# Queries and keys of two attentions turned by VectorE and device memory instead of TensorE transposes

## The diff under test

Four groups of transposes (MLA queries and keys, dilated queries and keys) leave TensorE; the rotated parts of the MLA stay there. VectorE turns each group in 32x32 blocks instead, one DMA writes it to device memory and four bring it back. The queries are then copied by ScalarE into the layout of before; the keys are read by the score matmuls as they land, in pieces of 32 columns. The copy of the rotated parts stands ahead of the gate's evacuation, and the keys of the MLA are sent out two units sooner than the default. The scan's squares go out one unit and come back two units later. Three hunks that only list the order of signals and of bank readers are left out, as is unchanged context.

```diff
@@ -189,8 +189,8 @@
           "mla cT": 64, "mla q 0": Q_AT, "mla q 1": Q_AT, "mla kv 0": KV_AT,
-          "mla kv 1": KV_AT, "ssd Y": 76, "mla qT": 85, "mla kT": 86, "mla rT": 87, "mla S 0": 89, "mla PT 0": 92,
-          "mla S 1": 93, "mla O 0": 94, "dil qT": 95, "mla PT 1": 96, "dil kT": 97, "mla O 1": 98, "dil S 0": 99,
+          "mla kv 1": KV_AT, "ssd Y": 76, "mla rT": 87, "mla S 0": 89, "mla PT 0": 92,
+          "mla S 1": 93, "mla O 0": 94, "mla PT 1": 96, "mla O 1": 98, "dil S 0": 99,
           "dil PT 0": 102, "dil S 1": 103, "dil O 0": 104, "dil PT 1": 106, "dil O 1": 108,
@@ -374,6 +373,11 @@
         SQUARES = {}
+        OUT, BACK = {"mla k": 3, "ssd y": 6}, {"mla k": 6, "dil k": 8, "ssd y": 9}
+        SQUARES["mla q"] = fold[:, :], A(3072, 1024), 79
+        SQUARES["mla k"] = A(6656, 1024), A(1024, 1024), 83
+        SQUARES["dil q"] = fold[:, :], u[:, 0, 0:1024], 90
+        SQUARES["dil k"] = u[:, 1, 0:1024], A(6656, 1024), 92
         SQUARES["ssd x"] = A(3072, 1024), A(3072, 1024), 62
@@ -405,7 +409,7 @@
         mtmp = [A(i * 512, 512, "p (t h d) -> p t h d", t=T, h=8) for i in range(4)]
-        mqT, mkT = two(A(0, 1024), 4), two(A(1024, 1024), 4)
+        mqT = two(A(0, 1024), 4)
         mrT = A(2048, 1024, "p (a b s) -> p a b s", a=2, b=2)
@@ -415,7 +419,7 @@
         dtmp = [A(5632 + i * 512, 512, "p (t h d) -> p t h d", t=T, h=4) for i in range(4)]
-        dqT, dkT = two(A(5632, 1024), 4), two(A(6656, 1024), 4)
+        dqT = two(A(5632, 1024), 4)
@@ -513,6 +517,11 @@
                 sp.wait_ge(squares_out_done[name], 16 * (l + 1))
+                if name == "mla k":
...
+                    sp.wait_ge(*reached("dve", l)("mla rope"))
+                if name == "dil k":
+                    sp.wait_ge(*reached("dve", l)("dil rope 1"))
                 away, to = squares_d[name].rearrange("(i b) (f c) -> f b i c", b=32, f=4), SQUARES[name][1]
@@ -540,9 +549,9 @@
                     for name, (_, _, at) in SQUARES.items():
-                        if n == at + 5:
+                        if n == at + OUT.get(name, 5):
                             squares_out(l, name)
-                        if n == at + 7:
+                        if n == at + BACK.get(name, 7):
                             squares_back(l, name)
@@ -867,15 +876,16 @@
-                def scores(m, i, kq, rope):
...
-                    pe.wait_ge(*act("mla rT" if rope else "dil kT"))
+                def scores(m, i, q, rope):
...
+                    pe.wait_ge(*act("mla rT" if rope else "dil qT"))
+                    pe.wait_ge(squares_in[f"{m} k"], 16 * 4 * (l + 1))
                     ps = bank()
                     parts = ((0, P, slice(0, P)), (P, P + S, slice(P, S)))
-                    q, k = kq
+                    k = SQUARES[f"{m} k"][1].rearrange("p (i h t a) -> p h t i a", i=4, h=4, t=T)
                     for r in range(2):
-                        for c0, c1, qs in parts:
-                            last = pe.matmul(ps[:, r, c0:c1], q[:, 2 * i + r, qs], k[:, 2 * i + r, 0:c1 - c0],
+                        for t, (c0, c1, qs) in enumerate(parts):
+                            last = pe.matmul(ps[:, r, c0:c1], q[:, 2 * i + r, qs], k[:, 2 * i + r, 0:t + 1],
                                              start=c0 == 0, stop=not rope and c0 == P)
@@ -906,20 +916,14 @@
-                def mla_qT():
+                def mla_rT():
                     pe.wait_ge(*dve("mla rope"))
-                    heads_T("mla qT", lambda t, h: mqk[:, t, h, 0:P])
...
-                def mla_kT():
-                    heads_T("mla kT", lambda t, h: mqk[:, t, 4 + h, 0:P])
...
-                def mla_rT():
                     rr = mrr.rearrange("p t (a b) d -> p t a (b d)", b=2)
...
                        "gla out": gla_out, "ssd cum": ssd_cum, "ssd gcol": ssd_gcol, "ssd CB": ssd_CB, "ssd Y": ssd_Y, "mla cT": mla_cT,
-                       "mla qT": mla_qT, "mla kT": mla_kT, "mla rT": mla_rT}
+                       "mla rT": mla_rT}
@@ -932,15 +936,10 @@
                             gla_level(i)
-                        elif name == "dil qT":
-                            pe.wait_ge(*dve("dil rope 1"))
-                            heads_T(name, lambda t, h: dqk[:, t, h])
-                        elif name == "dil kT":
-                            heads_T(name, lambda t, h: dqk[:, t, 4 + h])
                         elif name.startswith("mla S"):
-                            scores("mla", i, (mqT, mkT), True)
+                            scores("mla", i, mqT, True)
                         elif name.startswith("dil S"):
-                            scores("dil", i, (dqT, dkT), False)
+                            scores("dil", i, dqT, False)
                         elif name.startswith("mla PT"):
@@ -1051,6 +1050,9 @@
                         g = GATE_ORDER.index(GATE_BLOCK[b])
+                        if g == 0:
...
+                            act_.wait_ge(*me("mla qT"))
@@ -1201,9 +1203,15 @@
-                def heads_T(name, dst):
-                    act_.wait_ge(*pe(name))
-                    A_(dst, pair_of(name).rearrange("p b (k s) -> p (b k) s", k=2), ACT.Copy).then_inc(*signal("act", name))
+                def heads_T(name, to):
...
+                    act_.wait_ge(squares_in[name], 16 * 4 * (l + 1))
+                    act_.wait_ge(*dve("mla rope" if name == "mla q" else "dil rope 1"))
+                    A_(to.rearrange("p h (t i a) -> p i (h t) a", t=T, i=4), SQUARES[name][1].rearrange("p (i c a) -> p i c a", i=4, a=32), ACT.Copy).then_inc(*signal("act", name + "T"))
...
+                def mla_rT():
+                    act_.wait_ge(*pe("mla rT"))
+                    A_(mrT.rearrange("p a b s -> p (a b) s"), pair_of("mla rT").rearrange("p b (k s) -> p (b k) s", k=2), ACT.Copy).then_inc(*signal("act", "mla rT"))
@@ -1237,6 +1245,8 @@
                             yT(j)
+                    if n == slot("mla rT"):
+                        mla_rT()
                     if n in EVAC_AT:
@@ -1292,16 +1302,10 @@
                         head_sums("dil", 1)
-                    if n == slot("mla qT"):
-                        heads_T("mla qT", mqT)
-                    if n == slot("mla kT"):
-                        heads_T("mla kT", mkT)
-                    if n == slot("mla rT"):
-                        heads_T("mla rT", mrT.rearrange("p a b s -> p (a b) s"))
-                    if n == slot("dil qT"):
-                        heads_T("dil qT", dqT)
-                    if n == slot("dil kT"):
-                        heads_T("dil kT", dkT)
+                    if n == 88:
+                        heads_T("mla q", mqT)
+                    if n == 98:
+                        heads_T("dil q", dqT)
                     for m in ("mla", "dil"):
@@ -1634,8 +1638,22 @@
+                def head_squares(name):
...
+                    m, i = name[:3], "qkr".index(name[4])
...
+                    if name == "dil q":
+                        v.wait_ge(squares_out_done["mla q"], 16 * (l + 1))
+                    if name == "mla q" and l:
+                        v.wait_ge(squares_out_done["dil q"], 16 * l)
+                    v.wait_ge(*me(f"mla n {i} 1" if m == "mla" else f"dil rope {i}"))
+                    heads = (mqk if m == "mla" else dqk)[:, :, 4 * i:4 * i + 4, 0:P]
+                    turn_squares(SQUARES[name][0], heads).then_inc(*sig(f"{name} squares"))
...
                 def rope_products(name, after, x1, x2, tmp, nh, hd, step):
                     v.wait_ge(setup["act"], 1)
+                    if name == "dil rope 0":
+                        v.wait_ge(squares_out_done["mla k"], 16 * (l + 1))
                     v.wait_ge(*me(after))
@@ -1784,6 +1802,9 @@
                         ssd_y_squares()
+                    for name in ("mla q", "mla k"):
+                        if n == SQUARES[name][2]:
+                            head_squares(name)
                     if n == 83:
@@ -1797,6 +1818,9 @@
                             rope_sums(f"dil rope {i}", b[:, :, :, 0:64], b[:, :, :, 64:128], dtmp)
+                    for name in ("dil q", "dil k"):
+                        if n == SQUARES[name][2]:
+                            head_squares(name)
                     for m in ("mla", "dil"):
```

More of the change, by code:

```diff
@@ L200 @@
                "ssd cum": ("dve", "ssd row"), "ssd gcol": ("act", "ssd gcol"), "ssd CB": ("dve", "ssd CB"), "ssd Y": ("dve", "ssd yT"),
-               "mla cT": ("dve", "mla cT"), "mla qT": ("act", "mla qT"), "mla kT": ("act", "mla kT"), "mla rT": ("act", "mla rT"),
-               "dil qT": ("act", "dil qT"), "dil kT": ("act", "dil kT")}
+               "mla cT": ("dve", "mla cT"), "mla rT": ("act", "mla rT")}
 LAST_READER |= {f"gla level {n}": ("dve", f"gla merge {n}") for n in range(1, 8)}
@@ L231 @@
         "gla level 6, gla level 7, gla out, ssd cum, ssd gcol, ssd CB, "
-        "mla cT, ssd Y, mla qT, mla kT, mla rT, "
```

(11 more changed lines are left out.)

## The computation

```python
# DEPTH = 2, S = 256 tokens (T = 2 tiles of 128), D = 2048, four mixers of 512 columns
for l in range(DEPTH):
    u = rmsnorm(x, ln_g[l]) @ w_in[l]                    # 2048 x 6232
    ...
    # MLA: heads of 192 = 128 without and 64 with rotation
    q = (rmsnorm(c_q) @ w_uq).reshape(S, 4, 192)
    kv = (rmsnorm(c_kv) @ w_ukv).reshape(S, 4, 256)      # k_nope, v
    k = concat[k_nope, k_rope broadcast over heads]
    q, k = rmsnorm(q), rmsnorm(k)                        # per head
    q, k = (concat[a[..., :128], rope(a[..., 128:])] for a in (q, k))
    y_c = causal_attention(q, k, v) * silu(g_c)
    # dilated attention: four heads of 128, all rotated
    dq, dk = rope(rmsnorm(d_q)), rope(rmsnorm(d_k))
    y_d = dilated_attention(dq, dk, d_v) * silu(g_d)
    x = x + concat[y_a, y_b, y_c, y_d] @ w_out[l]        # 2048 x 2048
```

## The kernel as it stood

| | |
|---|---|
| time, median of 3 (lowest to highest) | 818.82 us (818.66 to 820.2) |
| the profiled execution: time, span | 818.9 us, 817.1 us |
| TensorE matmul busy | 810.3 us, 99% |
| VectorE busy | 608.8 us, 75% |
| ScalarE busy | 475.5 us, 58% |
| share of TensorE in the chain that ended last | 90% |
| moved by DMA | 161.47 MB, mean 198 GB/s |
| granted TensorE clock | 1.0 |

### One profiled run, no edit

One profiled execution on the slowest core, in us unless ns is written; L12 is line 12 of the kernel. 1 busy time (PEld: TensorE's weight loads), 2 busy tenths in 40 slices (PEclk: granted clock), 3 DMA queues, 4 the chain that ended last, 5 costly groups with the idle time before them and its releaser, 6 DMA issues.

```text
span 817.1 us, 11301 instructions
## 1 busy us (share of the span) xinstructions
PE 810.3 (99%) x4196; PEld 687.8 (84%) x4196; DVE 608.8 (75%) x1084; ACT 475.5 (58%) x786; POOL 59.1 (7%) x64
## 2 busy tenths in 40 slices
PE   8999999999999999999999999999999999999998
PEld 5888888999888888888888888889998888888886
DVE  6678799877896666678964977979779966665552
ACT  6666544776865576433556465457687575664331
POOL 7100000211400000000000000003014000000000
PEclk9999999999999999999999999999999999999999
DMA  9956544576774757555575655456767647676563
GB/s 329 352 207 210 193 136 148 142 244 182 219 241 160 224 163 232 190 194 188 178 249 188 193 161 181 117 161 169 232 202 235 196 152 212 191 223 214 192 198 112
DMA packets 54807, 161.47 MB, mean 198 GB/s; under 512 B 6304, under 2 KB 12112, under 8 KB 54752
## 3 DMA queue, kind: packets, MB, share of 16 engines
q1 hardware_dynamic: 54240, 160.47, 61.1%
q0 software_dynamic: 192, 0.07, 0.1%
q10 hardware_dynamic: 320, 0.21, 0.1%
HBM read 153.37 MB, written 7.36 MB: 197 GB/s over the span
## 4 chain that ended last, share of the span: by engine, by line
PE 90%; DVE 7%; issue 2%; DMA 1%; ACT 0%; SPq 0%; DVEq 0%; ACTq 0%
PE gemm L704 27%; PE gemm L713 27%; PE gemm L705 26%; DVE arena L1340 3%; DVE w_lo L1379 2%; PE pairs L878 1%; PE pairs L867 1%; PE pairs L854 1%; DMA raw<-in_weights_dram 1%; PE pairs L859 1%; PE pairs L855 1%; PE pairs L825 1%; PE pairs L770 1%; DVE arena L1463 1%; PE pairs L893 1%
## 5 line engine op out<-in xcount | busy, mean ns | idle before, releaser
L1379 DVE TENSOR_TENSOR w_lo<-raw,w_hi 128x1024 fp32r<-128x1024 f32 (+2 forms) x295 | 325.6, 1114 | 153.5 <-ACT w_hi L1018 152.3
L704 PE MATMUL gemm<-w_hi,a_hi 128*128 128x512 f32 (+1 forms) x1144 | 421.2, 374 | 0.5 <-ACT w_hi L1018 0.4
L705 PE MATMUL gemm<-w_hi,a_lo 128*128 128x512 f32 (+1 forms) x1144 | 414.4, 368 | 0.0
L1018 ACT ACTIVATE w_hi<-raw 128x1024 fp32r<-128x1024 f32 (+2 forms) x295 | 281.4, 968 | 209.8 <-PE gemm L713 137.7
L713 PE MATMUL gemm<-w_lo,a_hi 128*128 128x512 f32 (+1 forms) x1144 | 281.7, 368 | 0.2
L704 PEld LDWEIGHTS gemm<-w_hi,a_hi 128*128 128x128 f32 x1144 | 215.2, 188 | 36.3 <-issue 1.5
L705 PEld LDWEIGHTS gemm<-w_hi,a_lo 128*128 128x128 f32 x1144 | 215.3, 188 | 33.1
L713 PEld LDWEIGHTS gemm<-w_lo,a_hi 128*128 128x128 f32 x1144 | 203.3, 188 | 36.6 <-DVE w_lo L1379 1.9
L612 POOL TENSOR_TENSOR st<-st,powers 128x4 f32<-128x4 f32 (+2 forms) x8 | 8.6, 1078 | 428.2 <-ACT arena L1099 213.0
L1051 ACT ACTIVATE u<-gemm,st 128x512 f32<-128x512 f32 (+1 forms) x40 | 22.1, 605 | 17.8 <-PE gemm L713 17.8
L1214 ACT ACTIVATE arena<-arena,st 128x128 f32<-128x128 f32 (+1 forms) x32 | 13.1, 444 | 31.4 <-DVE st L1669 31.4
(11 more groups left out here) (197 smaller groups left out, 627.5 us busy)
## 6 DMA issues: line engine op xcount, KB each, us to landing
raw<-in_weights_dram SPq DMA_DIRECT2D x225, 512.0 KB, 4.2
raw<-in_weights_dram SPq DMA_DIRECT2D x64, 278.0 KB, 3.1
y_squares<-arena SPq DMA_DIRECT2D x6, 512.0 KB, 5.4
arena<-y_squares SPq DMA_DIRECT2D x24, 128.0 KB, 4.1
raw<-in_weights_dram SPq DMA_DIRECT2D x6, 384.0 KB, 3.6
x<-in_x_dram SPq DMA_DIRECT2D x4, 512.0 KB, 6.0
o<-ssd_rows SPq DMA_DIRECT2D x8, 256.0 KB, 5.4
param_rows<-in_params_dram SPq DMA_DIRECT2D x2, 904.0 KB, 7.7
```

The lines of the kernel that those rows point to most:

```text
L704: pe.matmul(acc_t[t], a_hi[:, k, tok[t]], hi, start=k == 0, stop=False)
L705: pe.matmul(acc_t[t], a_lo[:, k, tok[t]], hi, start=False, stop=False)
L1018: A_(w_hi[:, g % SPLIT, 0:c], raw[:, g % RAW, 0:c], ACT.Copy).then_inc(hi_done, 1)
L1379: TT(w_lo[:, g % SPLIT, 0:c], raw[:, g % RAW, 0:c], w_hi[:, g % SPLIT, 0:c].bitcast(F32), ALU.subtract).then_inc(split_done, 1)
```

## Expected

TensorE, busy for 99% of the span, was taken to bound the kernel. Removed transposes (-8.3 us, or 810.5 us) and added delay (about +4.6 us) gave 815.0 us with rounding, range 810.8 to 820.0 us.

## Timing with the edit

Change in run time: +0.43%.

| | before | after |
|---|---|---|
| time, median of 5 | 818.82 us | 822.92 us (820.84 to 823.57) |
| ratio, 95% interval | | 1.0043 (1.0031 to 1.0054) |
| the profiled execution: time, span | 818.9, 817.1 us | 821.59, 819.7 us |
| TensorE matmul busy | 810.3 us | 806.6 us |
| VectorE busy | 608.8 us | 618.3 us |

The change made the kernel slower by 4.1 us. The profiled execution is the second shortest of the five, 2.7 us over that of before.

A forecast was written before the change was run, and what follows sets the result against it.

The forecast's parts named there:

- What TensorE would give back: Four groups of eight head transposes in each of two layers, 64 in all, leave TensorE: -8.3 us.
- The keys read in pieces: Score matmuls keep their number and sizes and only read their keys in pieces of 32 columns; no cost was counted.
- The wait at an early split: Two VectorE pairs bring a low split 2.6 us later against 1.3 us margin; TensorE waits about 1.3 us a layer.
- the second term of the sum: TensorE's wait at the low split plus later weight loads, about +4.6 us over both layers.
- later weight loads: Behind that split the raw buffer frees later and the queue carries more: estimated another 1 us a layer.
- a forecast of faster: The whole kernel ends faster by over 0.2%, at 815.0 us; chance 0.70.
- some 3 MB more: Added traffic through the same queue as the weight loads, part of the estimate of another 1 us a layer.
- The way it was thought it might end slower: Issuing queue stands still for squares; two weight loads a layer 2.7 us late each, about 824 us; slower overall 0.13.

The follow-up runs named there:

- the first three runs: Changed kernel with dilated block transposes behind the first maximum, without new transfers, or without VectorE's block transposes: 818.69, 819.65 and 818.78 us.

## Afterwards

### Why the prediction was wrong

**The main cause of the slowdown.** The change made the kernel slower, 822.92 us beside 818.82 us, because the new path puts two things into a stretch where VectorE works without a pause: block transposes among the weight splits, and transfers among the weight loads. Both delay the row maximum of the first attention's first softmax. Its exponentials come that much later, and TensorE, which has to transpose them, waits 2.84 us for them in layer 0 and 3.23 us in layer 1, beside about 1 us a layer at an earlier split. With VectorE's new block transposes and all new transfers left out the kernel took 811.49 us beside 819.28 us of the kernel before. With only the MLA's two groups moved to the new path it took 823.65 us, and with only the dilated groups moved 815.27 us, beside the same 819.28 us. These halves don't add up: 4.4 us lost and 4.0 us gained would leave almost nothing, and the whole change lost 4.1 us. Both put their block transposes ahead of the same maximum and use the same spare time: with the dilated ones moved behind that maximum, both halves together took 818.69 us, 5.0 us less than the MLA's alone.

**What TensorE would give back** was put at 8.3 us, from the busy time of 64 transposes. This was about right: the 811.49 us are 7.8 us under 819.28 us, and in the profiled executions of before and after TensorE gained 7.3 us where the transposes had been. The keys read in pieces cost nothing; the score matmuls have the same durations as before.

**The wait at an early split**, that of gate unit 84, was put at 1.3 us a layer, from the two pairs of block transposes ahead of it. In the changed kernel TensorE's matmuls of units 84 and 85 fell back by 1.1 and 0.8 us. This step held, a little smaller.

**The delay added in front of TensorE, the second term of the sum, is the step that failed**, in its part beyond that split: later weight loads, put at 1 us a layer. The whole term was put at 4.6 us and took 10.7 us in the profiled execution. The argument stopped at the next weight split. It did not follow VectorE's delay down its own list to unit 92, where maximum, exponentials and transposes form a chain between engines. In the kernel before that chain had 3.07 us to spare. In layer 0 the change puts four pairs of block transposes ahead of it, 4 times 1.22 us, adds a wait of 0.55 us for a late high half, and lets TensorE arrive about 0.7 us sooner, as it gained 1.8 us and lost 1.1 us until then. The waits of 2.84 and 3.23 us follow, and with what comes right behind them 3.4 and 5.3 us on TensorE. The second term was thus mis-sized by 6.1 us, and a forecast of faster turned into slower. The traffic was underrated too: some 3 MB more were expected through the queue, and the change moved 8.4 MB more, 4.2 MB a layer.

**The way it was thought it might end slower**, the issuing queue standing still for the squares (the turned blocks) until two weight loads a layer come a whole unit late, at some 824 us, came near in time, but by luck: it is only part of the mechanism. Ahead of the first softmax of the changed kernel the queue stood still for squares on their way to device memory 0.7 us in layer 0 and 1.9 us in layer 1, not twice 2.7 us, and another 0.9 us in layer 0 for VectorE to finish some of them. The late load that held VectorE up had another delay there: its buffer was free at 231.59 us, the queue was issuing reads of squares and issued it at 233.51 us, and it was 7.6 us on its way. In layer 0 ScalarE waited up to 3.81 us for loads. From 215 to 240 us the median load took 6.4 us to land instead of 4.4 us, and the busy share of the 16 DMA engines rose from 77.6% to 92.7%; without the new transfers it was 4.3 us at 70.9%. How much of the late loads is the queue, and how much the engines being full, was not separated by a run. The Trainium skill says on its first page, Trainium Kernel Development and Optimization, under Key Constraints, that DMAs issued by different engines run on the same 16 DMA engines and interleave. By that, another issuing engine would not make room for them; no run here tried it.

**Two causes side by side.** Taken away one at a time they look small. Without the transfers the kernel took 819.65 us and without VectorE's transposes 818.78 us, 3.3 and 4.1 us less than the changed kernel's 822.92 us. Without both it was 811.49 us, 11.4 us less. ScalarE rounds each loaded weight unit into its high half, and VectorE takes the low half from that. So a high half needs its load, a low half needs its high half and VectorE's turn, and the later of two lines decides. The kernel with the dilated pairs moved behind the first maximum shows it: the next split began at 248.14 us instead of 248.13, because the time freed on VectorE became a longer wait for the high half, 1.42 instead of 0.55 us. That kernel took 818.69 us, no measurable difference to the kernel before.

**The clock** goes with another 1.5 us in the profiled execution of the change. In layer 0 it stayed at 1.00 after a wait of 2.84 us. In layer 1 it was 0.76 and 0.90 in the two stretches of 5 us that hold and follow a wait of 3.23 us, and 128x512 matmuls behind that wait started 0.43 us apart instead of 0.24 us. The Trainium skill, TensorE: Matmul & The Clock Gate, Part 1, knows two levels, 1.2 and 2.4 GHz. By that, 0.76 is a stretch that spent part of its time at the lower one, and the trace agrees: the starts stood 0.43 us apart up to unit 93's last matmuls, and then the eight score matmuls took 1.47 us, as before. Why it fell in one layer and not in the other stays open.

### What to carry to other kernels

When work goes from the bounding engine to one that looks free on average, read the stretch, not the average. Follow the delay down the receiving engine's list to every chain between engines, and compare it with what that chain has to spare: 2.44 us into 3.07 cost nothing here, 4.9 us cost TensorE 3.4 and more. Split such a change into groups and time each: here one half alone gains 4.0 us, and both together lose 4.1 us. And where removing either of two suspects gives little, remove both before acquitting them.

### What the runs showed of the hardware

- A wait of TensorE of some 2 to 3 us may or may not come with a lower clock. After 2.84 us in the changed kernel it stayed at 1.00; around a wait of 2.02 us with the MLA groups only it was 0.81 and 0.85. With VectorE's block transposes left out, the stretch of 5 us around a wait of 1.59 us was at 0.66, and eight score matmuls in it took 2.60 us instead of 1.48. Where it fell at the softmax of the changed kernel, the place cost 5.3 us instead of 3.4, 0.4 us of it a longer wait.
- Kernels with such waits scattered more; that the waits are the reason is not shown. The 25 executions of the kernel before beside the first three runs lie between 818.45 and 820.14 us, ten of the kernel with the dilated turns behind the maximum between 815.95 and 822.78, and four of the kernel without VectorE's new transposes and the new transfers, which has no such waits, between 810.98 and 811.73.
- A block transpose of 128x512 on VectorE took 0.69 us, but a pair delayed the list by 1.22 us: each instruction starts before the one ahead of it has ended (223.30, 1.30 us for the pair, and the next at 224.52 us).
- The four reads of 128 KB that bring a group back took SyncE's queue 1.8 to 2.5 us to issue, and a load whose buffer was already free stood behind them.
